# Projection units in pairs between the slots of a causal attention stage

## The edit

The list of slots of the causal stage gets repeated entries: units 0 and 1 in slot 0, 2 and 3 in slot 4, 4 and 5 in slot 8, 6 and 7 in slot 12, 8 in slot 16, 9 in slot 17, 10 and 11 in slot 18. The other stage (BM) keeps its list. A slot now holds a list of units, which TensorE projects and ScalarE evacuates one after the other. The slots of the weight splits follow the last unit of each chunk as before (slots 4, 12 and 18).

```diff
-        SLOTS = {"A": [0, 1, 2, 4, 6, 8, 10, 12, 14, 16, 17, 18], "BM": [1, 3, 5, 7, 9, 11, 13, 15, 17, 20, 22, 24]}
+        SLOTS = {"A": [0, 0, 4, 4, 8, 8, 12, 12, 16, 17, 18, 18], "BM": [1, 3, 5, 7, 9, 11, 13, 15, 17, 20, 22, 24]}
         for which, n0 in (("A", N_A), ("BM", N_BM)):
-            FILL[which] = {s: (n0 + i // 4, i % 4) for i, s in enumerate(SLOTS[which])}
-            SPLIT[which], SPLIT_LO[which] = {}, {}
+            FILL[which], SPLIT[which], SPLIT_LO[which] = {}, {}, {}
+            for i, s in enumerate(SLOTS[which]):
+                FILL[which].setdefault(s, []).append((n0 + i // 4, i % 4))
...
                     if unit_first:
-                        project_unit(*FILL[which][s - a])
+                        for unit in FILL[which][s - a]:
+                            project_unit(*unit)
...
-                    if fill:
-                        evacuate_unit(*fill)
+                    for unit in fill or ():
+                        evacuate_unit(*unit)
```

More of the change, by code:

```diff
@@ L512, in build_kernel @@
         for which, n0 in (("A", N_A), ("BM", N_BM)):
-            FILL[which] = {s: (n0 + i // 4, i % 4) for i, s in enumerate(SLOTS[which])}
-            SPLIT[which], SPLIT_LO[which] = {}, {}
+            FILL[which], SPLIT[which], SPLIT_LO[which] = {}, {}, {}
+            for i, s in enumerate(SLOTS[which]):
+                FILL[which].setdefault(s, []).append((n0 + i // 4, i % 4))
             if which == "BM":
                 SPLIT_LO[which] = {2: [(n0 + 1, 0)], 3: [(n0 + 1, 1)]}
-            for s, (n, k) in FILL[which].items():
-                if k == 3:
+            for i, s in enumerate(SLOTS[which]):
+                n = n0 + i // 4
+                if i % 4 == 3:
                     for half in range(2):
```

## The program it belongs to

```python
h = rms_norm(x, g_norm) @ w_in                 # 1024 -> all branches' columns
qa, ka, va, za, qkv_b, zb, qm, zm, gates = split(h)
def diff_attend(q, k, v, ...):                 # 4 heads, two maps per head
    s = einsum('bqhcd,bkhcd->bhcqk', q, k) * 64 ** -0.5 - slopes * dist
    p = softmax(where(dist >= 0, s, -1e30))
    a = p[:, :, 0] - lam * p[:, :, 1]
    return rms_norm(einsum('bhqk,bkhe->bqhe', a, v), g_subln) * (1 - lam_init)
p_a = (o_a * silu(za)) @ w_proj_a
```

## Where the time went without the edit

| | |
|---|---|
| median of three executions | 614.82 us |
| span of the profiled execution | 617.9 us |
| time of the profiled execution (of the three, the one that its span fits) | 618.05 us |
| TensorE busy | 600.6 us (97%) |
| VectorE busy | 315.1 us (51%) |
| ScalarE busy | 280.4 us (45%) |
| causal stage, about | 110 to 174 us of the span |

### Profiler output for the unedited kernel

The page is one execution under the profiler, slowest core; times in us unless marked ns, Lnnn a source line. Parts: engine busy times, 40 slices in busy tenths (PEclk is TensorE's granted clock), DMA queues, the critical chain, the costliest instruction groups (busy, mean ns, idle before and its releaser), DMA issues.

```text
span 617.9 us, 12108 instructions
## 1 busy us (share of the span) xinstructions
PE 600.6 (97%) x4945; PEld 556.9 (90%) x4945; DVE 315.1 (51%) x654; ACT 280.4 (45%) x573; POOL 97.2 (16%) x182
## 2 busy tenths in 40 slices
PE   7999999999999999999979999999999999999996
PEld 5999999888999999999968887789999999998774
DVE  3862213696514884575425656457645445235342
ACT  4964444576446423434444546455622422322142
POOL 2000100000013224556552422100000000010000
PEclk8899999999999999999979999999999999999999
DMA  8426443220235765777454534123442442251012
GB/s 302 148 73 236 140 150 124 69 69 2 69 112 193 245 201 181 229 230 242 150 172 135 163 103 153 46 70 103 124 134 85 137 132 74 69 195 48 0 37 102
DMA packets 58442, 81.02 MB, mean 131 GB/s; under 512 B 4602, under 2 KB 48178, under 8 KB 58131
## 3 DMA queue, kind: packets, MB, share of 16 engines
q1 hardware_dynamic: 49538, 54.54, 27.3%
q0 software_dynamic: 8848, 25.71, 13.3%
HBM read 72.99 MB, written 7.24 MB: 130 GB/s over the span
## 4 chain that ended last, share of the span: by engine, by line
PE 86%; DVE 4%; ACT 4%; DMA 3%; issue 1%; SPq 0%; POOL 0%; ACTq 0%; POOLq 0%
PE pj L773 19%; PE pj L774 19%; PE pj L775 18%; PE pt_bank L883 3%; PE ps L773 2%; PE po_bank L926 2%; PE ps L774 2%; PE ps L775 2%; PE ps L784 2%; PE ps L865 2%; DMA out<-stage 2%; PE po_bank L909 1%; DVE w_lo L1531 1%; PE ps L1148 1%; PE ps L1149 1%
## 5 line engine op out<-in xcount | busy, mean ns | idle before, releaser
L773 PE MATMUL pj<-xh,w_hi 128*128 128x260 f32 x1024 | 294.9, 288 | 0.1
L774 PE MATMUL pj<-xh,w_lo 128*128 128x260 f32 x1024 | 289.9, 283 | 0.0
L775 PE MATMUL pj<-xl,w_hi 128*128 128x260 f32 x1024 | 289.7, 283 | 0.0
L773 PEld LDWEIGHTS pj<-xh,w_hi 128*128 128x128 f32 x1024 | 193.6, 189 | 5.4 <-issue 3.8
L774 PEld LDWEIGHTS pj<-xh,w_lo 128*128 128x128 f32 x1024 | 193.6, 189 | 0.2
L775 PEld LDWEIGHTS pj<-xl,w_hi 128*128 128x128 f32 x1024 | 193.6, 189 | 0.0
L1531 DVE TENSOR_TENSOR w_lo<-w_raw,w_hi 128x1024 fp32r<-128x1024 f32 x76 | 90.4, 1221 | 138.4 <-ACT w_hi L1182 138.4
L1182 ACT ACTIVATE w_hi<-w_raw 128x1024 fp32r<-128x1024 f32 x76 | 76.9, 1049 | 0.0
L1253 ACT ACTIVATE gate<-pj 128x260 f32<-128x260 f32 x44 | 17.0, 387 | 69.1 <-PE pj L775 69.1
L1310 ACT ACTIVATE work<-pt_bank 128x512 f32<-128x512 f32 (+3 forms) x40 | 21.2, 531 | 19.3 <-PE pt_bank L883 18.5
L1253 ACT ACTIVATE region<-pj 128x260 f32<-128x260 f32 x28 | 10.8, 385 | 42.3 <-PE pj L775 42.3
(11 more groups left out here) (355 smaller groups left out, 964.9 us busy)
## 6 DMA issues: line engine op xcount, KB each, us to landing
w_raw<-in_w_in SPq DMA_DIRECT2D x64, 512.0 KB, 4.0
ring<-in_cache_diff_kv POOLq DMA_DIRECT2D x24, 256.0 KB, 3.5
out<-stage SPq DMA_DIRECT2D x19, 256.0 KB
w_raw<-in_w_out SPq DMA_DIRECT2D x8, 512.0 KB, 4.6
ring<-in_cache_mem_kv POOLq DMA_DIRECT2D x12, 256.0 KB, 3.7
w_raw<-in_w_mem_kv SPq DMA_DIRECT2D x4, 512.0 KB, 7.0
region<-in_x_prompt SPq DMA_DIRECT2D x4, 512.0 KB, 9.3
q_all<-q_rows POOLq DMA_DIRECT2D x8, 256.0 KB, 3.6
```

Source lines behind the costliest of these rows:

```text
L773: pe.matmul(out, wh, mh, start=(i == 0), stop=False)
L774: pe.matmul(out, wl, mh, start=False, stop=False)
L775: last = pe.matmul(out, wh, ml, start=False, stop=(i == n - 1))
```

## A guess before measuring

TensorE was taken as the causal stage's limit (busy 78.59 of 80 us). Waits of 1.2 + 1.0 + 0.4 less 0.5 gave 2.1 us, estimated at 1.7 for overlap: 616.5 us, range 614.4 to 619.5.

## Measured

Slower: a run takes 0.74% more time than it did.

The changed kernel takes 621.16 us against 616.64 us for the kernel before, the medians of 16 runs of each: a ratio of 1.0074, 95% interval 1.0052 to 1.0095, or 3.2 to 5.9 us more. Executions of one kernel lie 6 to 8 us apart (613.66 to 619.54 us before, apart from one run far out; 617.49 to 625.59 us after), so the median is what compares them.

A forecast was written before the change was run, and what follows sets the result against it.

The forecast's parts named there:

- the pairs hold TensorE busy: Causal stage: a bare stretch is about 6 us of TensorE work, and VectorE clears its remainder during a pair's 5.8 us.
- The waits of the first head: First head, without earlier values to fill its slots: scores(3) and scores(4) wait for VectorE's second and third maximum, 1.2 us.
- the small waits that were to go away: Causal stage, place not given: some small waits disappear with the change, about 0.5 us taken off the sum.
- The 1.0 us of waits in slots 4 to 6: Slots 4 to 6: values wait about 1 us, with two evacuations, probability copies and weight halves in one ScalarE queue.
- The walk: Causal stage: tracing the order of waits to see where VectorE or ScalarE stops keeping ahead of bare slots; summed to 2.1 us.
- the pipeline holds from the second head on: Causal stage after the first head: VectorE keeps up with the bare slots, clearing its remainder during the 5.8 us of a pair.
- 0.4 us for slot 13: Around slot 13, in the last head: values wait 0.4 us for ScalarE's queue.

## Looking back

### Why the prediction was wrong

The causal stage is measured here from the first scores to the last values; slot s handles one head and block of queries, four slots make a head, and slot 12 opens the fourth. In slot s TensorE computes scores(s), then the units of that slot (24 matmuls of the projection each, 2.88 us), then values(s-4); a slot without a unit is called bare. A low weight half is VectorE's part, 1.22 us, of preparing half a chunk of weights. The main cause of the longer time: the change takes the unit out of slot 14, so that slots 13 to 15 are bare, while slot 16 keeps a single unit, ahead of values(12). VectorE has two low weight halves to do in these bare slots and comes to the maximum of slot 15 about 2.3 us later than before (3.32 us behind the start of its scores instead of 1.00); ScalarE's exponentials wait for that maximum, the copy of the third head's output stands behind them in ScalarE's queue, and values(12) may not overwrite that output's bank before it is copied. There TensorE stands 1.8 us, and then its clock is at the lower level for about 3.5 us. With the units' old places restored from slot 10 on, the stage went from 65.94 to 62.11 us, against 61.52 before the change.

- **The direction and the middle of the stage were right.** The prediction was for a small loss (616.5 from 614.8 us, +1.7 us); the measured ratio, 1.0074, is 4.5 us between the medians. Of the 4.7 us between 616.5 and 621.16, 1.8 us are not the change's: the kernel before has a median of 616.64 us over 16 runs, where the prediction started from 614.82 over three. Its claim that the pairs hold TensorE busy was right for the second and third head: at equal units they took 0.03 and 0.02 us less than before.
- **The waits of the first head were sized well.** It said that scores(3) and scores(4) would wait 1.2 us together for VectorE's second and third maximum. The trace has 0.35 and 0.62 us. At equal units the first head lost 0.65 us, and with the 0.05 us gained in the second and third head that leaves about 0.4 us for the small waits that were to go away, put at 0.5.
- **The 1.0 us of waits in slots 4 to 6, for ScalarE's queue of evacuations, copies and weight halves, did not appear.** From the second head's first scores to the third's the two kernels took 12.67 and 12.70 us.
- **The step that failed was "the pipeline holds from the second head on", with only 0.4 us for slot 13.** The walk went through scores, maxima, exponentials, transposes and values, and left out one wait in the code: at the first block of a head, values wait until ScalarE has copied the head before out of the bank. In the middle heads that wait is covered by a pair: the copies started at 135.45 and 145.82 us, with values(4) and values(8) at 137.73 and 150.24 us. The first of them came 4.05 us behind the scores of its slot, with two low halves in the slots before, the second 1.93 us, with none. So the lateness was there in the second head too, hidden by its pair. At slot 16 only one unit stands in front, and the copy started at 160.59 us, when the unit was over. The term was 0.4 us in the sum, and 3.82 us in the trace.
- **The price of a wait was taken as its length.** With 15 unused matmuls put into the wait, values(12) came just as late but the granted clock stayed at 1.00, and the stage took 64.39 instead of 65.94 us. So of the 3.82 us some 1.55 are the slower clock behind the wait, and the other 2.27 the wait with what stands around it. The whole executions agree: the 16 with the change had a mean granted clock of 0.9860, the 31 of the kernel before 0.9882. By a line fitted through those 31 (0.58 us for each 0.001), an estimate, 1.3 of the 4.3 us between the two means go with the clock, and 3.0 us stand at equal clock. The granted clock is 0.50 from 162 to 164 us, which is 1.2 of 2.4 GHz; the matmuls start 0.22 us apart instead of 0.12. The Trainium skill says under "What's actually happening" on its page "TensorE: Matmul & The Clock Gate" that the gate follows how busy TensorE has been lately; the trace agrees, with 1.00 when the wait was filled and 0.50 when it was not.
- **Which link of the chain matters.** Copying the output ahead of the exponentials of slot 15, with all units where the change puts them, took 3.6 us off the last head (27.26 instead of 30.85 us from scores(12) to values(15)). Moving the two low halves of slots 13 and 14 to slots 16 and 17 took off the same (27.25 us). Either link cut is enough, and both kernels then ran level with the kernel before, at ratios of 1.0005 (0.9976 to 1.0035) and 0.9999 (0.9967 to 1.0032). In their profiles the stage is still 0.8 to 0.9 us longer than before (a clock drop in the second head of one of them left out); the times cannot resolve that.

What is left open: how often the clock also falls behind the two short waits of the first head. One of the five profiles with the pairs shows it, at 1.5 us. With the wait filled, the granted clock was also higher outside the stage (a mean of 0.9914 over ten executions), and no run shows why.

### What to carry to other kernels

When filler work is moved, walk not only the main chain of each slot but every wait on a buffer that is freed once per head or per block, and look at it where the filler in front of it is shortest: at the turn from steady state to drain. Work of a second engine that has no deadline, like the weight halves here, belongs behind the last item that the pipeline waits for, not in the slots that have just lost their cover. Compare the length of the stage between two fixed instructions, at equal work, since the spans of two single executions differed by parts that the change never touched.

### What the hardware showed that was not expected

A single standstill of 1.82 us cost TensorE another 1.55 us through a clock of 0.50 behind it, so the wait was worth nearly twice its length. Two waits of 0.35 and 0.62 us, with 1.4 us of work between them, left the clock at 1.00 in four profiles and were followed by 0.54 and 0.61 in a fifth, with the same instructions: the same waits do not always cost the same.
